# Passes of 4, 4, 3 and 3 tiles instead of 4, 3, 4 and 3 in a streaming encoder layer on eight cores

## The chip, the cores and the metric

The kernel runs on the 8 cores of one Trainium2 chip. Each core has TensorE (matrix multiplications into PSUM), VectorE, ScalarE, GpSimd and SyncE, which run their own instruction queues in order and meet at semaphores. The cores share no data here. The time of a run is that of its slowest core, in device microseconds; the kernel before took 666.76 us (median of 3 runs, 666.34 to 670.88).

## What is computed

One layer of a hybrid encoder, for a prompt of 2048 tokens and a sample of 64. The part that matters is the recurrent (SSD) branch: RMSNorm, a projection to x, B, C and dt, a causal convolution of four taps with SiLU, and a state that is carried from chunk to chunk:

```
h = rmsnorm(x, norm_w)
q, k, v, z_a, xbc, z_b, dt_raw, g_a, g_b = jnp.split(h @ w_in, split_points(SPLITS), axis=-1)
xbc = causal_conv(xpad, conv_w, conv_b)
xs, bm, cm = jnp.split(xbc, [D_SSD, D_SSD + N_GROUPS * D_STATE], axis=-1)
dt = jax.nn.softplus(dt_raw + dt_bias)
y, h_last = ssd_scan(xs, dt, a, bm, cm, h0)
```

Beside it stands an attention branch over a window of 128 tokens, and both are gated, projected and added to x. All is float32.

## The kernel before

Each core owns 256 tokens of the prompt and 8 of the sample. Its output needs the state that all earlier tokens leave, so each core also works through the 1792 tokens ahead of its own (masked where there are none): 14 tiles of 128 tokens, in four passes, the latest tokens first. `PASS_TILES` says how many tiles a pass takes. Pass 1 also projects the core's own tokens.

A pass is a run of steps, one per 128 channels: B0, B1, x0 to x7, and C0, C1 at the end of pass 1. In a step TensorE projects the pass's columns (`project`, L1667 to L1669: three matmuls for each of eight parts of the 1024 inputs, since both h and the weights are split into a high and a low part). A pass of 516 columns (4 tiles and 4 columns of lead) is projected in two pieces of 258, one of 388 columns (3 tiles) in one piece. ScalarE copies the result out of PSUM and starts the convolution (L838, L852), VectorE adds three taps (L1337), ScalarE applies SiLU (L861 to L864). Two steps later TensorE turns the tile (`turn`, L1843), VectorE weighs it with decays (`weigh_x`, L1351), and a step after that TensorE multiplies it into the state (`make_state`, L1856) and VectorE adds that (L1364). In each step ScalarE and VectorE also split the weights of three steps ahead (L741 and L1164).

Two other things are woven into the steps. The dt projection of a pass (`project_dt`, L1799 and L1800) comes behind x6 of the pass before it, for pass 2 behind C1; TensorE turns it (`turn_dt`, L1811), VectorE makes tables of it in two stages, and TensorE sums them (`cumulate`, L1820 and L1821) behind x0. And in each pass the next pass's h is made: VectorE scales x by the norm (`scale`, L1201, the first of two blocks in halves behind x1 and x2, the second behind x3), ScalarE takes the high part (`high_h`, L757), VectorE the low part (`low_h`, L1210, one block behind x4, one behind x5; in pass 1 all of it three steps later). The dt projection of the next pass waits for the second low part.

The norm of passes 2 to 4 comes from rows of x. In pass 1, GpSimd loads one tile of rows per step (`load_row`, L636), ScalarE squares it and sums each row (`square_row`, L745). When enough rows are there, GpSimd turns the sums into roots (`row_roots`, L643 to L647) and puts them on a diagonal (`spread_pass`, L652), and TensorE multiplies the diagonal by ones (`mean`, L1696), which gives the factor for each column. `ROW_GROUPS` sets which rows make the first batch: when step number `ROW_GROUPS[0]` of pass 1 comes up, counted from 0, GpSimd does `row_roots` for as many rows and then `spread_pass(2)`. TensorE does the two `mean` of pass 2 behind steps 5 and 6 of pass 1 (x3 and x4). What is queued behind them on TensorE is the rest of the pass.

The order is written out by hand for each engine. The core of GpSimd's:

```
for t in CONV_ORDER:
    if t in TAILED:
        keep_tails(t)
    if t[2] == 1:
        load_row(PASS_STEP[t] + 1)
        if PASS_STEP[t] == ROW_GROUPS[0]:
            row_roots(0, ROW_GROUPS[0])
            spread_pass(2)
```

Of the kernel before, what the change touches and what calls it, by code (L numbers as in the profile page):

```python
# [19 lines left out]
ALU = mybir.AluOpType  # L20
# [4 lines left out]
P = 128  # L25
# [23 lines left out]
PASS_TILES = {1: 4, 2: 3, 3: 4, 4: 3}  # L49
# [5 lines left out]
COLS_A, COLS_B = PASS_COLS[1], PASS_COLS[2]  # L55
# [20 lines left out]
C_IDENT, C_TRI, C_HEAD, C_MEAN, C_GROUP, C_ONES = (i * P for i in range(6))  # L76
C_SUM = 6 * P
# [6 lines left out]
ROW_GROUPS = (4, 6)  # L84
# [54 lines left out]
BLOCK_COLS = COLS_A // 2  # L139
# [14 lines left out]
def segments():  # L154

    order = [("v", 1, 0)]
    for t in STREAM[2:]:
        order.append(t)
        if t in DT_BEHIND:
            order.append(("dt", 0, DT_BEHIND[t]))  # L160
    out = []
    for t in order:
        kind, n, p = t
        if kind == "v":
            pieces = [("v", u, 2 * P) for u in range(UNITS)]
        elif kind == "k":
            pieces = [("o", 0, HO)]
        elif kind in ("dt", "B", "x"):
            if BUFFER[p] == "a":
                pieces = [("a", 0, COLS_A // 2), ("a", COLS_A // 2, COLS_A // 2)]  # L170
            else:
                pieces = [("b", 0, COLS_B)]
            if p == 1:
                pieces.append(("o", HALO, TAIL))
        elif kind == "C":
            pieces = [("o", HALO - LEAD, CONV_C)]
        else:
# [53 lines left out]
def build_program():  # L231
# [48 lines left out]
    words_a, hp_words = 2 * KT * COLS_A, 2 * KT * (COLS_A + COLS_B)  # L280
# [21 lines left out]
    w_dt_raw = sb("w_dt_raw", [P, KT, NH])  # L302
# [7 lines left out]
    parts = {"a": columns(hp, 0, COLS_A), "b": columns(hp, words_a, COLS_B), "o": (ho_hi, ho_lo)}  # L310
    wholes = {"a": columns(hp_f, 0, COLS_A), "b": columns(hp_f, words_a, COLS_B), "o": (ho_hi_f, ho_lo_f)}
# [27 lines left out]
    not_sink = words(a.take(2 * KT), 2, KT)  # L339

# [20 lines left out]
    dt_rows, zb_gate = words(at, COLS_A, rows=2 * NH), words(at, KT, DENSE)  # L361
# [15 lines left out]
    m_sq = zb_gate  # L377
# [16 lines left out]
    head_mean, all_mean = consts[:, C_HEAD:C_HEAD + P], consts[:, C_MEAN:C_MEAN + P]  # L394
    minus_half = consts[:, C_HALF:C_HALF + max(ROW_GROUPS)]
    group_mean, ones = consts[:, C_GROUP:C_GROUP + P], consts[:, C_ONES:C_ONES + P]
# [98 lines left out]
    with es, nc.Block() as block:  # L495
# [71 lines left out]
        def _(pool):  # L567
# [33 lines left out]
            def load_small():  # L601

                pool.dma_start(w_dt_raw[:, :, :].rearrange("p k n -> p (k n)"), w_dt_in).then_inc(M["w_dt_in"], 16)
# [69 lines left out]
            pool.wait_ge(M["consts_in"], 16)  # L673
            load_row(0)
# [51 lines left out]
        def _(act):  # L726
# [423 lines left out]
        def _(dve):  # L1150
# [496 lines left out]
        def _(pe):  # L1647
# [25 lines left out]
            def mean(b):  # L1673
                buffer, c, n, _ = BLOCKS[b]
                if b in IN_PSUM:
                    pe.wait_ge(S["squared"], b + 1)
                    for k in range(KT):
                        mm = pe.matmul(mean_place(b)[0], all_mean, worked(buffer, c, n, 1)[:, k, :],
                                       start=k == 0, stop=k == KT - 1)
# [18 lines left out]
                pe.matmul(mean_place(b)[0], all_mean, column_sums[:, b % 2, 0:n],  # L1698
# [368 lines left out]
def constants(core):  # L2067
# [6 lines left out]
    out[:, C_MEAN:C_MEAN + P] = 1.0 / D  # L2074
    out[:, C_GROUP:C_GROUP + P] = 2.0 / D
# [86 lines left out]
```

## Time and profile before

| | |
|---|---|
| median of 3 runs | 666.76 us |
| the profiled execution | 668.2 us |
| its span, slowest core (core 3) | 666.3 us |
| spans of the 8 cores | 659.3 to 666.3 us |
| TensorE busy | 610.4 us (92%) |
| VectorE busy | 441.1 us (66%) |
| ScalarE busy | 355.0 us (53%) |
| GpSimd busy | 74.2 us (11%) |

The profile is that of one execution, read on the slowest core, in microseconds from the start of its span. PE is TensorE, PEld its weight loads, DVE VectorE, ACT ScalarE, POOL GpSimd, SP SyncE; L1696 is line 1696 of the kernel before. A row of the timeline has the start, the length, the engine, the line, the output and inputs, and in brackets how long the engine had been idle and what released it. A row of the stretches has the start and end, the length, the busy time and number of instructions of PE, PEld, DVE, ACT and POOL, the granted clock of TensorE (1.00 is full speed), the busy share of the DMA engines and GB/s. A row of the waits has who waited for whom, the total in us, how many times, and the longest. Matmuls are pipelined, so one lasts longer than the distance to the next.

### The profile page before, as it was taken

Reading aid. Unit: us, or ns where it says so; the run is one execution under the profiler, and the core shown is the slowest. Engines: PE = TensorE matmul, PEld = TensorE weight load, DVE = VectorE, ACT = ScalarE, POOL = GpSimd, SP = SyncE. Lnnn points to the kernel's source line nnn. Section 1 sums busy time; section 2 is a strip of 40 time slices with the busy share of each in tenths; the row PEclk is TensorE's granted clock in tenths of the full one; section 3 lists DMA queues with packets and bytes.
Section 4 is the critical chain, followed back from the end, with each engine's and each line's share of the span. In section 5 each row is a group of like instructions: output and inputs, shape, how many; then the busy total and the mean of one; then the engine's idle time right before and its main releaser. Section 6 shows DMA issues by size and latency. Waiting matters only on the chain.

```text
span 666.3 us, 13144 instructions; the slowest of 8 cores (659.3 to 666.3 us)
## 1 busy us (share of the span) xinstructions
PE 610.4 (92%) x4508; PEld 584.5 (88%) x4508; DVE 441.1 (66%) x777; ACT 355.0 (53%) x643; POOL 74.2 (11%) x115
## 2 busy tenths in 40 slices
PE   6898988499999998879799999999997989999898
PEld 4797987489999998879699999899996979998897
DVE  2969889502655467568938795776789682657654
ACT  3558757622765465458435753584484433265432
POOL 0130024210103012400020002000011210100000
PEclk9999999789999999989999999999998987899989
DMA  7643673121433236223252322933342422348653
GB/s 212 195 133 126 187 209 98 32 64 32 128 96 119 78 96 200 85 74 106 74 151 74 87 73 75 229 113 94 106 150 63 135 90 93 108 148 244 202 159 127
DMA packets 30944, 81.07 MB, mean 122 GB/s; under 512 B 3232, under 2 KB 13344, under 8 KB 30880
## 3 DMA queue, kind: packets, MB, share of 16 engines
q1 hardware_dynamic: 27248, 67.60, 33.5%
q0 software_dynamic: 3632, 12.64, 7.3%
q8 instruction: 37, 0.61, 0.4%
q14 instruction: 27, 0.22, 0.1%
HBM read 77.23 MB, written 2.73 MB: 120 GB/s over the span
## 4 chain that ended last, share of the span: by engine, by line
PE 61%; DVE 15%; ACT 8%; issue 8%; DMA 6%; DVEq 1%; POOL 0%; ACTq 0%; SPq 0%; POOLq 0%
PE banks L1667 16%; PE banks L1668 15%; PE banks L1669 15%; DMA w_lo_f<-w_tiles 5%; DVE w_lo L1164 3%; DVE shared L1337 3%; PE banks L1856 2%; DVE hp_f L1201 2%; PE banks L1843 2%; ACT w_hi L741 2%; PE banks L1799 1%; DMA ho_hi_f<-x_t 1%; PE banks L1800 1%; ACT shared L803 1%; ACT shared L852 1%
## 5 line engine op out<-in xcount | busy, mean ns | idle before, releaser
L1667 PE MATMUL banks<-hp,w_hi 128*128 128x258 f32 (+2 forms) x544 | 166.9, 307 | 2.8 <-DVE w_lo L1164 2.8
L1337 DVE SCALAR_TENSOR_TENSOR shared<-shared,params_sb 128x385 f32<-128x385 f32 (+3 forms) x126 | 96.0, 762 | 106.6 <-POOL shared L575 59.5
L1668 PE MATMUL banks<-hp,w_hi 128*128 128x258 f32 (+2 forms) x544 | 163.5, 300 | 0.0
L1669 PE MATMUL banks<-hp,w_lo 128*128 128x258 f32 (+2 forms) x544 | 163.5, 300 | 0.0
L741 ACT ACTIVATE w_hi<-w_lo_f 128x1024 fp32r<-128x1024 f32 x110 | 115.5, 1051 | 89.6 <-DMA w_lo_f<-w_tiles 85.7
L1164 DVE TENSOR_TENSOR w_lo<-w_lo_f,w_hi 128x1024 fp32r<-128x1024 f32 x103 | 126.4, 1228 | 51.0 <-ACT w_hi L741 49.9
L1667 PE MATMUL banks<-ho_hi,w_hi 128*128 128x264 f32 (+3 forms) x432 | 133.1, 308 | 1.9 <-DVE shared L1233 1.0
L1668 PE MATMUL banks<-ho_lo,w_hi 128*128 128x264 f32 (+3 forms) x432 | 128.3, 297 | 0.0
L1669 PE MATMUL banks<-ho_hi,w_lo 128*128 128x264 f32 (+3 forms) x432 | 128.0, 296 | 0.0
L1667 PEld LDWEIGHTS banks<-hp,w_hi 128*128 128x128 f32 x544 | 103.3, 190 | 3.5 <-issue 3.2
L1668 PEld LDWEIGHTS banks<-hp,w_hi 128*128 128x128 f32 x544 | 103.2, 190 | 0.1
L1669 PEld LDWEIGHTS banks<-hp,w_lo 128*128 128x128 f32 x544 | 102.9, 189 | 0.0
L1667 PEld LDWEIGHTS banks<-ho_hi,w_hi 128*128 128x128 f32 x432 | 83.8, 194 | 5.7 <-issue 5.2
L1668 PEld LDWEIGHTS banks<-ho_lo,w_hi 128*128 128x128 f32 x432 | 83.7, 194 | 0.8 <-issue 0.5
L1669 PEld LDWEIGHTS banks<-ho_hi,w_lo 128*128 128x128 f32 x432 | 83.3, 193 | 0.0
L838 ACT ACTIVATE shared<-banks 128x258 f32<-128x258 f32 (+3 forms) x72 | 30.1, 420 | 76.3 <-PE banks L1669 76.3
L1667 PE MATMUL banks<-at_hi,w_hi 128*128 128x264 f32 x128 | 40.4, 316 | 1.1 <-DVE at_lo L1384 0.6
L1668 PE MATMUL banks<-at_lo,w_hi 128*128 128x264 f32 x128 | 39.3, 307 | 0.0
L1669 PE MATMUL banks<-at_hi,w_lo 128*128 128x264 f32 x128 | 39.3, 307 | 0.0
L852 ACT ACTIVATE shared<-shared,params_sb 128x385 f32<-128x385 f32 (+3 forms) x42 | 34.6, 823 | 8.4 <-ACT shared L838 7.2
L864 ACT ACTIVATE shared<-shared 128x512 f32<-128x512 f32 (+1 forms) x40 | 22.9, 571 | 18.1 <-DVE shared L1337 17.9
L1856 PE MATMUL banks<-shared 128*128 128x128 f32 x224 | 30.7, 277 | 0.0
(245 smaller groups left out, 901.6 us busy)
## 6 DMA issues: line engine op xcount, KB each, us to landing
w_lo_f<-w_tiles SPq DMA_DIRECT2D x110, 512.0 KB, 3.9
row_tile<-x_rows POOLq DMA_DIRECT2D x10, 512.0 KB, 3.8
hp_f<-x_t SPq DMA_DIRECT2D x2, 1032.0 KB, 14.0
hp_f<-x_t POOLq DMA_DIRECT2D x2, 1032.0 KB, 11.9
hp_f<-acs_dram POOLq DMA_DIRECT2D x2, 1024.0 KB, 13.5
hp_f<-x_t SPq DMA_DIRECT2D x2, 776.0 KB, 9.2
hp_f<-x_t POOLq DMA_DIRECT2D x2, 776.0 KB, 9.6
shared<-x_t SPq DMA_DIRECT2D x1, 1056.0 KB, 11.1
```

The source lines that it names most:

```text
L741: act.activation(w_hi[:, i % SLOTS, :, :], w_raw[:, i % SLOTS, :, :], ACT.Copy).then_inc(S["w_hi_ready"], 1)
L838: act.activation(pre[:, slot, at:at + n], bank_of(s)[:, 0:n], ACT.Copy).then_inc(S["act_emptied"], 1)
L852: act.activation(acc[:, i % 3, H0:at], pre[:, slot, H0:at], ACT.Identity, bias=conv_wb[:, c, TAPS:TAPS + 1], scale=conv_wb[:, c, H0:TAPS]) ...
L864: last = act.activation(acc[:, i % 3, LEAD:PASS_COLS[p]], acc[:, i % 3, LEAD:PASS_COLS[p]], ACT.Silu)
L1164: dve.tensor_tensor(w_lo[:, i % SLOTS, :, :], w_raw[:, i % SLOTS, :, :], w_hi[:, i % SLOTS, :, :].bitcast(FP32), ALU.subtract).then_inc(S[ ...
L1201: last = dve.scalar_tensor_tensor(h[:, k, :], x[:, k, :], params[:, A_NORM + k:A_NORM + k + 1], mean_place(b)[1], ALU.mult, ALU.mult)
L1337: ins = dve.scalar_tensor_tensor(acc[:, i % 3, H0:n], pre[:, slot, j:n - H0 + j], conv_wb[:, c, j:j + 1], acc[:, i % 3, H0:n], ALU.mult, A ...
L1667: pe.matmul(out, w_hi[:, w, k, :], hi[:, k, :], start=k == 0, stop=False)
L1668: pe.matmul(out, w_hi[:, w, k, :], lo[:, k, :], start=False, stop=False)
L1669: mm = pe.matmul(out, w_lo[:, w, k, :], hi[:, k, :], start=False, stop=k == KT - 1)
L1843: mm = pe.transpose(banks[:, 3, m * P:(m + 1) * P], acc[:, slot, LEAD + m * P:LEAD + (m + 1) * P], ident)
L1856: mm = pe.matmul(banks[:, 5 + i % 2, 0:P], b_tok[:, p % 2, m, g * P:(g + 1) * P], xw[:, i % 2, m, :], start=m == 0, stop=m == PASS_TILES[p ...
```

## The change

Passes 2 and 3 change places in width: pass 2 takes 4 tiles, pass 3 takes 3. Both h buffers get 516 columns. The first batch of row statistics has five rows in place of four, the second five in place of six. Scratch tiles move into regions that are idle when they are used: the row tile and the rows of sums into the attention's region, the raw dt weights into the state, the Newton scratch into attention's and the norm's tiles; three waits come with it. Two constant matrices (1/D and 2/D) give way to the ones, and their factors go into the activation's scale, the Newton step and the norm weights. The core of the diff (left out are places where only names follow):

```diff
-PASS_TILES = {1: 4, 2: 3, 3: 4, 4: 3}
+PASS_TILES = {1: 4, 2: 4, 3: 3, 4: 3}
...
-COLS_A, COLS_B = PASS_COLS[1], PASS_COLS[2]
+COLS = max(PASS_COLS.values())
...
-C_IDENT, C_TRI, C_HEAD, C_MEAN, C_GROUP, C_ONES = (i * P for i in range(6))
-C_SUM = 6 * P
+C_IDENT, C_TRI, C_HEAD, C_ONES = (i * P for i in range(4))
+C_SUM = 4 * P
...
-ROW_GROUPS = (4, 6)
+ROW_GROUPS = (5, 5)
...
-            if BUFFER[p] == "a":
-                pieces = [("a", 0, COLS_A // 2), ("a", COLS_A // 2, COLS_A // 2)]
+            if PASS_COLS[p] > BANK:
+                pieces = [(BUFFER[p], i * COLS // 2, COLS // 2) for i in range(2)]
             else:
-                pieces = [("b", 0, COLS_B)]
+                pieces = [(BUFFER[p], 0, PASS_COLS[p])]
...
-    words_a, hp_words = 2 * KT * COLS_A, 2 * KT * (COLS_A + COLS_B)
+    words_a, hp_words = 2 * KT * COLS, 2 * KT * 2 * COLS
...
-    row_tile, row_stats = sb("row_tile", [P, D]), sb("row_stats", [P, 4, len(ROW_ORDER)])
-    newton = sb("newton", [P, HO])
-    acs_rows = sb("acs_rows", [NH, DENSE])
+    row_stats = sb("row_stats", [P, 4, len(ROW_ORDER)])
...
-    w_dt_raw = sb("w_dt_raw", [P, KT, NH])
...
+    newton = words(a.take(BLOCK_COLS), BLOCK_COLS)
+    w_dt_raw = words(0, KT, NH, of=state)
...
+    row_tile, acs_rows = words(at + COLS, D), words(at + COLS + D, DENSE, rows=NH)
...
-                own(pool.tensor_scalar(t, t, 1.0, -3.0, ALU.mult, ALU.add))
+                own(pool.tensor_scalar(t, t, float(D), -3.0 * D, ALU.mult, ALU.add))
...
+            pool.wait_ge(S["weighed"], UNITS)
             load_row(0)
...
-                own(act.activation(out, psum, ACT.Ln, bias=eps))
+                own(act.activation(out, psum, ACT.Ln, bias=eps, scale=1.0 / D))
...
                 act.wait_ge(S["dt_turned"], PASSES)
+                act.wait_ge(M["acs_out"], 16)
...
-                own(dve.scalar_tensor_tensor(t, mean, EPS, t, ALU.add, ALU.mult))
-                dve.scalar_tensor_tensor(r, t, -3.0, r, ALU.add, ALU.mult).then_inc(S[ready], 1)
+                own(dve.scalar_tensor_tensor(t, total, count * EPS, t, ALU.add, ALU.mult))
+                dve.scalar_tensor_tensor(r, t, -3.0 * count, r, ALU.add, ALU.mult).then_inc(S[ready], 1)
...
-                        mm = pe.matmul(mean_place(b)[0], all_mean, worked(buffer, c, n, 1)[:, k, :],
+                        mm = pe.matmul(mean_place(b)[0], ones, worked(buffer, c, n, 1)[:, k, :],
```

On GpSimd, in pass 1: the three copies are the tails of a step (`keep_tails`), the DMA is the next step's row load, the rows on `row_stats` are `row_roots`, those into `column_sums` the spread for pass 2. Before, from the tails of step x2 on:

```order
L573 COPY tails<-shared 128x3
L574 COPY tails<-shared 128x3
L575 COPY shared<-params_sb 128x3
L636 DMA row_tile<-x_rows 128x1024
L643 TENSOR_SCALAR row_stats<-row_stats 128x4
L644 TENSOR_TENSOR row_stats<-row_stats,consts_sb 128x4
L645 TENSOR_TENSOR row_stats<-row_stats 128x4
L646 TENSOR_TENSOR row_stats<-row_stats 128x4
L647 TENSOR_SCALAR row_stats<-row_stats 128x4
L652 TENSOR_SCALAR column_sums<-consts_sb,row_stats 128x4
L652 TENSOR_SCALAR column_sums<-consts_sb,row_stats 128x128 x3
```

Now, from the row load of step x2 on (line numbers are one less):

```order
L635 DMA shared<-x_rows 128x1024
L572 COPY tails<-shared 128x3
L573 COPY tails<-shared 128x3
L574 COPY shared<-params_sb 128x3
L635 DMA shared<-x_rows 128x1024
L642 TENSOR_SCALAR row_stats<-row_stats 128x5
L643 TENSOR_TENSOR row_stats<-row_stats,consts_sb 128x5
L644 TENSOR_TENSOR row_stats<-row_stats 128x5
L645 TENSOR_TENSOR row_stats<-row_stats 128x5
L646 TENSOR_SCALAR row_stats<-row_stats 128x5
L651 TENSOR_SCALAR column_sums<-consts_sb,row_stats 128x4
L651 TENSOR_SCALAR column_sums<-consts_sb,row_stats 128x128 x4
```

The batch stands one step later, behind the tails of x3, and the spread has one operation more.

On TensorE, behind step x3 of pass 1: L1843 turns x1, L1856 adds x0 to the state, L1696 is the first `mean` of pass 2, and the matmuls behind it project x4.

```order
 L1843 MATMUL banks<-consts_sb,shared 128x128 x4
 L1856 MATMUL banks<-shared 128x128 x4
-L1696 MATMUL banks<-column_sums,consts_sb 128x194
+L1696 MATMUL banks<-column_sums,consts_sb 128x258
 L1667 MATMUL banks<-hp,w_hi 128x258
 L1668 MATMUL banks<-hp,w_hi 128x258
```

Here only the width changes, and the place stays.

On VectorE, in the three-tile pass that prepares another one, from x2 on: taps, a weighed x tile, a weight's low part, a quarter or half of the scaling, and the first low part of the next h. Before (pass 2):

```order
L1337 SCALAR_TENSOR_TENSOR shared<-shared,params_sb 128x385 x3
L1351 TENSOR_TENSOR shared<-banks,tables 128x384
L1164 TENSOR_TENSOR w_lo<-w_lo_f,w_hi 128x1024
L1201 SCALAR_TENSOR_TENSOR hp_f<-hp_f,params_sb,mean_sq 128x258 x4
L1337 SCALAR_TENSOR_TENSOR shared<-shared,params_sb 128x385 x3
L1351 TENSOR_TENSOR shared<-banks,tables 128x384
L1364 TENSOR_TENSOR state<-state,banks 128x128
L1164 TENSOR_TENSOR w_lo<-w_lo_f,w_hi 128x1024
L1201 SCALAR_TENSOR_TENSOR hp_f<-hp_f,params_sb,mean_sq 128x258 x8
```

Now (pass 3):

```order
L1337 SCALAR_TENSOR_TENSOR shared<-shared,params_sb 128x385 x3
L1351 TENSOR_TENSOR shared<-banks,tables 128x384
L1165 TENSOR_TENSOR w_lo<-w_lo_f,w_hi 128x1024
L1201 SCALAR_TENSOR_TENSOR hp_f<-hp_f,params_sb,mean_sq 128x194 x4
L1337 SCALAR_TENSOR_TENSOR shared<-shared,params_sb 128x385 x3
L1351 TENSOR_TENSOR shared<-banks,tables 128x384
L1364 TENSOR_TENSOR state<-state,banks 128x128
L1165 TENSOR_TENSOR w_lo<-w_lo_f,w_hi 128x1024
L1201 SCALAR_TENSOR_TENSOR hp_f<-hp_f,params_sb,mean_sq 128x194 x8
```

The order is the same; the scaling is 194 columns wide in place of 258.

## Rows read from the trace of the kernel before

**Rows 1.** Busy time by stretch, passes 1 to 3: length, then each engine's us.

```profile
149.00:254.00 105.00, 105.00 (x817) 104.46 (x816) 56.10 (x90) 56.91 (x107) 13.28 (x45) 1.00 0.31 92
...
271.50:338.60 67.10, 57.40 (x341) 54.72 (x339) 46.93 (x91) 36.03 (x54) 3.14 (x6) 0.97 0.24 72
338.60:411.80 73.20, 73.20 (x607) 72.03 (x606) 53.89 (x101) 41.06 (x64) 3.84 (x6) 1.00 0.33 95
```

**Rows 2.** Waits of TensorE in pass 2, then pass 4: us, times, longest.

```profile
PE banks L1820 <- DVE tables L1303: 4.2, 1, 4.2
PE banks L1843 <- DVE shared L1351: 3.1, 3, 1.4
PE banks L1799 <- DVE hp L1210: 2.5, 1, 2.5
...
PE banks L1843 <- DVE shared L1351: 1.5, 2, 1.2
PE banks L1820 <- DVE tables L1303: 0.8, 1, 0.8
```

**Rows 3.** Timeline of TensorE at the end of step x3, pass 1: start, us.

```profile
210.44 0.49 PE L1696 MATMUL banks<-column_sums,consts_sb 128*128 128x194 f32 x2
```

**Rows 4.** Timeline of GpSimd, steps x2 and x3 of pass 1, then pass 2.

```profile
203.84 0.53 POOL L636 DMA_DIRECT2D row_tile<-x_rows  x1 [1.99 <-ACT row_tile L745]
204.44 1.06 POOL L643 TENSOR_SCALAR row_stats<-row_stats 128x4 f32<-128x4 f32 x1
...
208.18 1.64 POOL L652 TENSOR_SCALAR column_sums<-consts_sb,row_stats 128x4 f32<-128x4 f32 x4 [0.24 <-POOL row_stats L647]
...
213.66 0.65 POOL L636 DMA_DIRECT2D row_tile<-x_rows  x1 [1.98 <-ACT row_tile L745]
...
272.81 2.06 POOL L652 TENSOR_SCALAR column_sums<-consts_sb,row_stats 128x4 f32<-128x4 f32 x5 [0.24 <-POOL row_stats L647]
```

**Rows 5.** Timeline of ScalarE in step x3 of pass 1.

```profile
212.91 0.18 ACT L745 ACTIVATION_READ_ACCUMULATOR row_tile<-row_tile 128x1 f32 x1
```

**Rows 6.** Instructions on row_stats: ns min/median/max.

```profile
L643 POOL TENSOR_SCALAR row_stats<-row_stats x2: 201/630/1058, 204.4 to 268.7; 128x4 f32<-128x4 f32 x1, 128x6 f32<-128x6 f32 x1
...
L647 POOL TENSOR_SCALAR row_stats<-row_stats x2: 202/730/1257, 207.7 to 271.3; 128x4 f32<-128x4 f32 x1, 128x6 f32<-128x6 f32 x1
```

**Rows 7.** All waits of TensorE, then stretches with the granted clock behind PEclk.

```profile
PE banks L1768 <- DVE shared L1262: 12.5, 4, 6.6
...
133.20:137.40 4.20, 4.20 (x20) 4.20 (x21) 1.30 (x2) 1.02 (x1) 0.00 (x0) 0.50 0.00 0
...
291.00:294.40 3.40, 3.40 (x13) 3.21 (x13) 2.97 (x7) 0.64 (x2) 0.00 (x0) 0.50 0.00 0
```

**Rows 8.** Timeline of TensorE: 258 and 328 columns of step B1, pass 1.

```profile
160.16 0.39 PE L1667 MATMUL banks<-hp,w_hi 128*128 128x258 f32 x1
...
166.03 0.31 PE L1667 MATMUL banks<-ho_hi,w_hi 128*128 128x328 f32 x1
```

**Rows 9.** Timeline of VectorE: scaling and low part, 194 and 258 columns wide.

```profile
249.94 2.73 DVE L1201 SCALAR_TENSOR_TENSOR hp_f<-hp_f,params_sb,mean_sq 128x194 f32<-128x194 f32 x8
...
260.64 1.77 DVE L1210 TENSOR_TENSOR hp<-hp_f,hp 128x1552 fp32r<-128x1552 f32 x1
...
314.82 3.27 DVE L1201 SCALAR_TENSOR_TENSOR hp_f<-hp_f,params_sb,mean_sq 128x258 f32<-128x258 f32 x8
...
321.78 2.30 DVE L1210 TENSOR_TENSOR hp<-hp_f,hp 128x2064 fp32r<-128x2064 f32 x1
```

**Rows 10.** Groups by line and shape: busy us, mean ns of one.

```profile
L1337 DVE SCALAR_TENSOR_TENSOR shared<-shared,params_sb 128x385 f32<-128x385 f32 x60 | 37.1, 619 | 28.5 <-ACT shared L852 24.3
...
L1337 DVE SCALAR_TENSOR_TENSOR shared<-shared,params_sb 128x513 f32<-128x513 f32 x30 | 22.6, 753 | 16.1 <-ACT shared L852 13.9
```

**Rows 11.** DMA issues: count, KB each, us to landing.

```profile
consts_sb<-consts SPq DMA_DIRECT2D x1, 412.5 KB, 8.9
```

**Rows 12.** Instructions on row_tile: ns min/median/max, first and last start.

```profile
L745 ACT ACTIVATE row_tile<-row_tile x10: 1042/1046/1060, 166.8 to 256.9; 128x1024 f32<-128x1024 f32 x10
```

More of the change, by code:

```diff
@@ L138 @@
                for i in range(2)]
[L139 removed]
+BLOCK_COLS = COLS // 2
 TILE_OF = {p: PASS_START[p] // P for p in PASS_TILES}
@@ L308, in columns @@
         return [of[:, at + i * KT * n:at + (i + 1) * KT * n].rearrange("p (k n) -> p k n", k=KT) for i in range(2)]
-    parts = {"a": columns(hp, 0, COLS_A), "b": columns(hp, words_a, COLS_B), "o": (ho_hi, ho_lo)}
-    wholes = {"a": columns(hp_f, 0, COLS_A), "b": columns(hp_f, words_a, COLS_B), "o": (ho_hi_f, ho_lo_f)}
+    parts = {"a": columns(hp, 0, COLS), "b": columns(hp, words_a, COLS), "o": (ho_hi, ho_lo)}
+    wholes = {"a": columns(hp_f, 0, COLS), "b": columns(hp_f, words_a, COLS), "o": (ho_hi_f, ho_lo_f)}
     at_raw = at_lo_f[:, :, :]
@@ L360, in build_program @@
     at = a.take(KT * DENSE)
-    dt_rows, zb_gate = words(at, COLS_A, rows=2 * NH), words(at, KT, DENSE)
+    dt_rows, zb_gate = words(at, COLS, rows=2 * NH), words(at, KT, DENSE)
+    row_tile, acs_rows = words(at + COLS, D), words(at + COLS + D, DENSE, rows=NH)
     dt_rows = {p: dt_rows if p > 1 else state[0:2 * NH, 0:WIDE] for p in PASS_TILES}
@@ L376, in build_program @@
     state_s = words(a.take(D), D, of=hp_f)
-    m_sq = zb_gate
+    m_sq, m_newton = zb_gate, spread[:, 0:DENSE]
     m_ms = words(a.take(2 * DENSE), 2, DENSE, of=hp_f)
@@ L393, in build_program @@
     ident, tri = consts[:, C_IDENT:C_IDENT + P], consts[:, C_TRI:C_TRI + P]
-    head_mean, all_mean = consts[:, C_HEAD:C_HEAD + P], consts[:, C_MEAN:C_MEAN + P]
+    head_mean, ones = consts[:, C_HEAD:C_HEAD + P], consts[:, C_ONES:C_ONES + P]
     minus_half = consts[:, C_HALF:C_HALF + max(ROW_GROUPS)]
-    group_mean, ones = consts[:, C_GROUP:C_GROUP + P], consts[:, C_ONES:C_ONES + P]
     add_parts = consts[0:2 * NH, C_SUM:C_SUM + NH]
@@ L601, in load_small @@
             def load_small():
-                pool.dma_start(w_dt_raw[:, :, :].rearrange("p k n -> p (k n)"), w_dt_in).then_inc(M["w_dt_in"], 16)
+                pool.dma_start(state[:, 0:KT * NH], w_dt_in).then_inc(M["w_dt_in"], 16)
                 pool.dma_start(v_win[0:CHUNK, UNITS - 1, :], cached_v).then_inc(M["cached_v_in"], 16)
@@ L992, in y_roots @@
                 act.wait_ge(S["y_mean_made"], KT)
-                own(act.activation(m_ms, banks[:, 6:8, 0:DENSE], ACT.Ln, bias=eps))
+                own(act.activation(m_ms, banks[:, 6:8, 0:DENSE], ACT.Ln, bias=eps, scale=2.0 / D))
                 act.activation(m_ms, m_ms, ACT.Exp, scale=-0.5).then_inc(S["y_root"], 1)
@@ L1177, in sum_squares, with refine @@
                                   AX.X, ALU.add).then_inc(S["summed"], 1)
-            def refine(r, mean, ready):
-                t = newton[:, 0:r.shape[1]]
+            def refine(r, total, count, t, ready):
                 own(dve.tensor_tensor(t, r, r, ALU.mult))
-                own(dve.scalar_tensor_tensor(t, mean, EPS, t, ALU.add, ALU.mult))
-                dve.scalar_tensor_tensor(r, t, -3.0, r, ALU.add, ALU.mult).then_inc(S[ready], 1)
+                own(dve.scalar_tensor_tensor(t, total, count * EPS, t, ALU.add, ALU.mult))
+                dve.scalar_tensor_tensor(r, t, -3.0 * count, r, ALU.add, ALU.mult).then_inc(S[ready], 1)
             def rstd(b):
                 dve.wait_ge(S["root_made"], b + 1)
-                mean, r = mean_place(b)
-                refine(r, mean, "rstd_made")
+                total, r = mean_place(b)
+                refine(r, total, D, newton[:, 0:r.shape[1]], "rstd_made")
             def scale(b, ks=range(KT)):
@@ L1508, in _ @@
             dve.wait_ge(M["params_in"], 16)
-            for at, n, factor in ((A_NORM, KT, -0.5), (A_QW, 1, -0.5 * HEAD ** -0.5), (A_KW, 1, -0.5), (A_SSDN, KT, -0.5)):
+            for at, n, factor in ((A_NORM, KT, -0.5 / D), (A_QW, 1, -0.5 * HEAD ** -0.5), (A_KW, 1, -0.5), (A_SSDN, KT, -1.0 / D)):
                 v = params[:, at:at + n]
@@ L1697, in mean @@
                     return
-                pe.matmul(mean_place(b)[0], all_mean, column_sums[:, b % 2, 0:n],
+                pe.matmul(mean_place(b)[0], ones, column_sums[:, b % 2, 0:n],
                           start=True, stop=True).then_inc(S["mean_made"], 1)
@@ L1951, in y_mean @@
                 pe.wait_ge(S["y_squared"], f + 1)
-                pe.matmul(banks[:, 6 + g, 0:DENSE], group_mean, m_sq[:, f, :], start=f % 4 == 0, stop=f % 4 == 3)\
+                pe.matmul(banks[:, 6 + g, 0:DENSE], ones, m_sq[:, f, :], start=f % 4 == 0, stop=f % 4 == 3)\
                     .then_inc(S["y_mean_made"], 1)
```

4 lines of the change are left out of this document (1 added, 3 removed).

## The prediction

> **What bounds the kernel now.** I read the views in this order: the stretches by pass, the waits of TensorE in each pass, the timelines around the places that the diff touches, and the stretches with the granted clock. In pass 1 TensorE is busy for all of its 105.0 us, while VectorE works 56.1 us and GpSimd 13.3 us; pass 3 (four tiles before) is as dense, 73.2 of 73.2 us; pass 2 (three tiles) is busy for 57.4 of 67.1 us [rows 1]. So TensorE sets the time, and where it waits in pass 2 it waits for VectorE: 4.2 us once for the decay tables ahead of the cumulative sums (L1820), 3.1 us in three waits for a weighed x tile (L1843), 2.5 us once for the low part of the next pass's h, behind which the dt projection L1799 is queued. Pass 4, three tiles too but with no next pass to prepare, waits 1.5 and 0.8 us at the same kinds of place [rows 2]. The reader is to see two things there: a microsecond that TensorE loses in passes 1 and 3 is lost to the whole, and a three-tile pass that has to prepare a four-tile one is VectorE's.
>
> **The forecast's first term: a new wait in pass 1.** The row statistics feed the spread that TensorE multiplies in L1696. Their group for pass 2 grows from four rows to five, and the test that starts `row_roots` and `spread_pass(2)` moves with it, from step x2 of pass 1 (step 4) to x3 (step 5). The multiplication stays where it was, behind step x3's projection. Before, it began at 210.44 [rows 3] and the spread was done at 208.18 + 1.64 = 209.82 [rows 4], a margin of 0.6 us against a step of about 11. Now the start has to be worked out in step x3. ScalarE's sum of row 5 ends at 212.91 + 0.18 = 213.09 [rows 5]. GpSimd then issues the next row's load, 213.66 + 0.65 = 214.31 [rows 4], and only then the five operations on the statistics. In x2 these and their gaps took from 204.44 to 208.18, 3.74 us, with 0.07 us between the load's end and them [rows 4]. The spread has five operations in place of four; five took 2.06 us in the later batch [rows 4]. Sum: 214.31 + 0.07 + 3.74 + 2.06 = 220.18, which is 9.7 us behind 210.44. The ends: L643 took 1.06 us here and 0.20 us in the later batch, L647 0.20 here and 1.26 there [rows 6], so 9.7 - 0.9 = 8.8 and 9.7 + 1.1 = 10.8. I take 9.7, since VectorE stands at the same place of its step in x3 as in x2.
>
> The Trainium skill has a rule for these two durations: in "SBUF — State Buffer", section "Who interferes with whom", GpSimd's reads and a VectorE instruction with two SBUF inputs shut each other out for a whole instruction. By that rule all five operations would take the short time if VectorE were idle, and the wait would be near its lower end, 8.8; it isn't idle in x3, so the trace's 1.06 us beside the taps agrees with the rule and with 9.7.
>
> Behind the waiting multiplication on TensorE stands the projection of x4, and with it all of pass 1; ScalarE's evacuations, VectorE's taps and GpSimd's tails wait for that. TensorE had no wait in pass 1 to give back, so I count the 9.7 us in full.
>
> **Second term: the clock behind that wait.** TensorE's longest wait before is 6.6 us (L1768, in attention) [rows 7]. Behind it the granted clock was 0.50 (1.2 GHz, of the two levels 1.2 and 2.4 GHz) for 4.2 us of work with 20 matmuls [rows 7]. At full clock, 48 matmuls of 258 columns took 166.03 - 160.16 = 5.87 us, 0.122 each [rows 8], so those 20 were worth 2.4 us and 1.8 were lost. Behind the 4.2 us wait of pass 2 the clock was down for 3.4 us with 13 matmuls [rows 2, 7]; half of that is 1.7. For a wait of 9.7 us I take 1.9, with 1.3 and 2.5 as ends.
>
> **Third term: passes 2 and 3 trade widths.** Projections, turns and state products are the same in number and shape over both passes, so TensorE's own work cancels, and only the waits change. Before they cost 4.2 + 3.1 + 2.5 = 9.8 us [rows 2], and 1.7 for the clock behind the first: 11.5. After:
>
> - Into pass 2: VectorE's last low part before the dt projection is now 2.30 instead of 1.77 us [rows 9], and nothing covers it: 0.5, and 0.1 from the one before it. 0.6.
> - The decay tables: a four-tile step is 1.6 us longer on TensorE ((73.2 - 57.4)/10) [rows 1]; two steps stand between the dt turn and L1820, so TensorE arrives 3.2 later. VectorE's chain to the tables has two sets of three taps in it, each 753 instead of 619 ns [rows 10]: 0.8, and 0.1 for ScalarE's wider tap. The wait becomes 4.2 - 3.2 + 0.9 = 1.9. Waits of 2.5 left the clock up on this core, so no clock term. The ends are 0 and 4.2.
> - The rest of pass 2 is a four-tile pass that prepares a three-tile one, as pass 3 was: no wait.
> - Pass 3, three tiles preparing three: 0.8 at its tables as in pass 4 [rows 2]. In its x steps VectorE is spared two sets of eight scalings (3.27 to 2.73) and two low parts (2.30 to 1.77) [rows 9], 2.1 us in all. Taken off pass 2's 3.1 + 2.5 = 5.6 this leaves 3.5. Counted by work instead, from pass 4's 1.5 with none of it to 5.6 with 11.1 us of it, 9.0 us gives 4.8. I take 4.2; the ends are pass 4's 1.5 and pass 2's 5.6.
>
> That is 0.6 + 1.9 + 0.8 + 4.2 = 7.5, against 11.5: a gain of 4.0. With all the good ends (0.6 + 0 + 0.8 + 1.5 = 2.9) it is 8.6. With all the bad ones (0.6 + 4.2 + 0.8 + 5.6, and the clock's 1.7 as before, 12.9) it is a loss of 1.4.
>
> **What costs nothing, and its cover.** The constants shrink from 825 to 568 columns, 412.5 to 284 KB; they land 8.9 us after issue [rows 11] beside the first block of x, for which the kernel's first work waits. Between 0 and 1.0 us; I take 0.3. The first row load now waits for the last attention product, ahead of pass 1; its row is squared at 166.8 [rows 12], so the load has the 17.8 us of pass 1 ahead of that. On GpSimd only the tails of step B0 are queued behind it, and these wait for that step's projection. Without that cover pass 1's rows would all come later by what the load does. `zb_silu` in pass 4 waits for a small DMA issued in pass 2, with all of pass 3 between. The loads of pass 2's x are a third larger, but go out in attention, with most of pass 1 ahead of their use. Pass 3's loads are a quarter smaller. The factors moved from the constants into Ln, Newton step and weights change no shape. The second group of rows has five columns for six.
>
> **Sum.** The profiled execution took 668.2 us (span 666.3 and 1.9 around it). 668.2 + 9.7 + 1.9 - 4.0 - 0.3 = 675.5. The median of the runs, 666.8, lies 1.4 below that execution, so 674.1 for the median.
>
> **Rivals.**
>
> - *The passes balance better than that.* If VectorE keeps up in pass 3 as it does in pass 4, and the tables are in time, the good ends give 8.6: 668.2 + 9.7 + 1.9 - 8.6 - 0.3 - 1.4 = 669.5. For it speaks that VectorE works 46.9 of pass 2's 67.1 us only [rows 1]; against it, that TensorE's waits there lie just where scaling and low parts stand.
> - *Faster: the spread isn't late.* If GpSimd had it before 210.44, both first terms vanish: 668.2 - 4.0 - 0.3 - 1.4 = 662.5, and 657.9 with the good ends. It decides at row 5: that row would have to be summed a step earlier, and the order of ScalarE and GpSimd doesn't show that. This is also the case in which the change does just what it says.
> - *The shorter waits cost the clock as well.* If the waits of about 2 us at the tables and at pass 3's dt projection each lower the clock on the core that ends last, 1.7 apiece [rows 7], with pass 3 at its bad end: 674.1 + 3.4 + 1.4 = 678.9. The waits of 2.5 without a fall speak against it.
>
> **How the numbers follow.** The forecast has 0.58, better balance 0.27, faster 0.04, the clock 0.11. The likeliest time is 674.1. The range runs from the balanced case, 669.5, to 679.0, the clock case; beyond lie the fast case and the tails of these two. One per cent is about what a measurement of this kernel can tell from no change; slower by more means over 673.4. The forecast's own range, 671 to 677, lies about two thirds above that: 0.39, and with the clock case 0.50. The balanced case and the rest of the forecast are within 1%: 0.46. Faster by over 1% is 0.04.
>
> **What would show it.** In the profile of the changed kernel: L1696's first matmul pair in pass 1 with some 9.7 us of idle ahead of it, released by GpSimd's spread; PEclk at 0.50 behind it for about 4 us; pass 2 with one wait of about 2 us at the cumulative sums and none later; pass 3 with VectorE's waits at L1843 and L1799 of about 4 us in all. The forecast is wrong if the pair starts without a wait, or if passes 2 and 3 together lose less than 3 or more than 10 us to VectorE.

## The result

The changed kernel took 678.78 us (median of 5 runs), the kernel before 670.51 in the runs beside it. One of the five, at 703.18 us, fell into a slower state, as executions of the kernel before at times do too (696.45 us beside the experiments); the medians count such executions, the ratios don't. The ratio is 1.0135, with a 95% interval of 1.0088 to 1.0182, which is 9 us, from 5.9 to 12.2. Timed once more, beside the experiments below, the ratio was 1.0139 (1.0064 to 1.0214). The forecast was 674.1 in place of 678.8: the kernel before had its median at 670.5 in the larger set of runs, 3.7 over the 666.8 that the forecast started from, and the change cost 8.3 by the medians where 7.3 were forecast. The last figure looks close, but a step of its third term was wrong.

| profiled execution | before (core 3) | changed (core 6) |
|---|---|---|
| span of the slowest core | 666.3 us | 675.3 us |
| start, up to the first projection of pass 1 | 149.1 | 149.9 |
| pass 1, up to pass 2's dt projection | 119.6 | 133.3 |
| from there to pass 3's dt projection | 61.8 | 70.9 |
| from there to pass 4's dt projection | 72.5 | 64.8 |
| pass 4, up to the first za projection | 66.4 | 64.2 |
| the rest | 197.0 | 192.2 |

Pass 1 got 13.7 us longer. The three stretches behind it, 200.7 us before and 199.9 now, gave back 0.8 between these two cores. Averaged over the eight cores it was 3.0 (202.1 to 199.1), because not every core lost the clock there, as shown below. Start and rest differ from core to core within one execution (the rest took 186.3 to 197.0 us on the changed kernel's eight cores), so the argument goes by the four stretches in the middle. These are the changed kernel's rows for them, busy time by stretch, columns as in [rows 1] (the same cuts as in the table, so not the windows of [rows 1]):

```profile
149.90:283.20 133.30, 118.86 (x895) 117.01 (x894) 70.44 (x104) 67.53 (x123) 20.53 (x57) 0.96 0.30 96
283.20:354.10 70.90, 68.84 (x549) 67.63 (x549) 48.55 (x91) 36.73 (x60) 4.51 (x9) 0.95 0.19 62
354.10:418.90 64.80, 60.29 (x386) 57.27 (x386) 50.49 (x101) 38.56 (x57) 4.25 (x6) 1.00 0.35 114
418.90:483.10 64.20, 61.28 (x378) 58.87 (x378) 43.47 (x88) 36.08 (x53) 4.04 (x4) 1.00 0.46 125
```

Column four is TensorE's busy time. In pass 1, dense before, it leaves 14.4 us open; its granted clock is 0.96 there and 0.95 in the next stretch.

**The wait in pass 1.** TensorE's timeline at the end of step x3 (L1843, L1856 and the first mean) and GpSimd's from the row load of x3 on, core 6; the answer to [rows 3] and [rows 4]:

```profile
210.26 0.27 PE L1843 MATMUL banks<-consts_sb,shared 128*128 128x128 f32 x1
210.37 1.06 PE L1856 MATMUL banks<-shared 128*128 128x128 f32 x8
221.32 1.20 PE L1696 MATMUL banks<-column_sums,consts_sb 128*128 128x258 f32 x2 [9.89 <-POOL column_sums L651]
```

```profile
214.47 0.53 POOL L635 DMA_DIRECT2D shared<-x_rows  x1 [1.98 <-ACT shared L745]
215.08 1.07 POOL L642 TENSOR_SCALAR row_stats<-row_stats 128x5 f32<-128x5 f32 x1
216.30 1.21 POOL L643 TENSOR_TENSOR row_stats<-row_stats,consts_sb 128x5 f32<-128x5 f32 x1
217.65 0.42 POOL L644 TENSOR_TENSOR row_stats<-row_stats 128x5 f32<-128x5 f32 x1
218.21 0.20 POOL L645 TENSOR_TENSOR row_stats<-row_stats 128x5 f32<-128x5 f32 x1
218.57 0.20 POOL L646 TENSOR_SCALAR row_stats<-row_stats 128x5 f32<-128x5 f32 x1 [0.16 <-POOL row_stats L645]
219.01 2.06 POOL L651 TENSOR_SCALAR column_sums<-consts_sb,row_stats 128x4 f32<-128x4 f32 x5 [0.24 <-POOL row_stats L646]
```

TensorE stands for 9.89 us. The batch begins at once behind the row load and ends at 221.07: what is late is its start, which hangs on row 5, not its length.

**The clock.** Stretches with TensorE's granted clock (column nine), core 6: behind that wait, behind the wait for the dt projection of pass 2, and behind the one for the decay tables; the answer to [rows 7]:

```profile
221.40:226.40 5.00, 5.00 (x21) 4.82 (x22) 0.00 (x0) 0.00 (x0) 0.00 (x0) 0.50 0.00 0
...
284.40:287.80 3.40, 3.40 (x19) 2.70 (x17) 2.54 (x5) 0.38 (x1) 2.71 (x7) 0.50 0.00 0
...
311.70:315.10 3.40, 3.40 (x18) 3.40 (x17) 2.77 (x8) 0.00 (x0) 0.00 (x0) 0.50 0.02 5
```

The waits themselves, for pass 1 up to the dt projection, then passes 2, 3 and 4, as in [rows 2]:

```profile
PE banks L1696 <- POOL column_sums L651: 9.9, 1, 9.9
PE banks L1843 <- DVE shared L1351: 2.3, 2, 1.2
PE banks L1799 <- DVE hp L1210: 2.2, 1, 2.2
...
PE banks L1820 <- DVE tables L1303: 2.1, 1, 2.1
...
PE banks L1799 <- DVE hp L1210: 2.0, 1, 2.0
PE banks L1843 <- DVE shared L1351: 1.7, 2, 1.1
PE banks L1820 <- DVE tables L1303: 0.8, 1, 0.8
...
PE banks L1843 <- DVE shared L1351: 1.9, 2, 1.1
PE banks L1820 <- DVE tables L1303: 1.1, 1, 1.1
```

So two waits of 2.2 and 2.1 us each had half clock (1.2 GHz) behind them on the core that ended last. All eight cores show these two waits at the same length, but the clock did not fall on all: the stretch between the dt projections of passes 2 and 3 took 70.9 us on cores 2, 3, 5, 6 and 7 and 67.8 or 67.9 on cores 0, 1 and 4. The difference, 3.1, is what the two falls cost. On cores 2 and 7 it fell once more, behind the 2.0 us wait in pass 3, and pass 4 took 65.7 us in place of 64.2.

### The profile page after: what moved, and what is told of

Its sections match the earlier page's. It is cut to its first block, busy times and chain, and to the rows that moved or that the text cites. A ratio compares the mean times of both kernels' runs of the same rounds, so it can differ in the third digit from the quotient of the medians.

```text
span 675.3 us, 13146 instructions; the slowest of 8 cores (666.9 to 675.3 us)
## 1 busy us (share of the span) xinstructions
PE 610.4 (90%) x4508; PEld 583.9 (86%) x4508; DVE 442.3 (65%) x777; ACT 355.1 (53%) x643; POOL 74.1 (11%) x115
## 4 chain that ended last, share of the span: by engine, by line
PE 61%; DVE 15%; issue 9%; ACT 8%; DMA 5%; POOL 1%; DVEq 0%; ACTq 0%; POOLq 0%; SPq 0%
PE banks L1667 16%; PE banks L1668 16%; PE banks L1669 16%; DMA w_lo_f<-w_tiles 4%; DVE w_lo L1165 3%; DVE shared L1337 3%; PE banks L1856 2%; DVE hp_f L1201 2%; PE banks L1843 1%; PE banks L1799 1%; DMA ho_hi_f<-x_t 1%; PE banks L1800 1%; ACT shared L803 1%; ACT w_hi L741 1%; DVE shared L1351 1%
## 5 line engine op out<-in xcount | busy, mean ns | idle before, releaser
L1667 PEld LDWEIGHTS banks<-hp,w_hi 128*128 128x128 f32 x544 | 104.5, 192 | 1.7 <-issue 1.4
L1668 PEld LDWEIGHTS banks<-hp,w_hi 128*128 128x128 f32 x544 | 104.4, 192 | 0.1
L1667 PE MATMUL banks<-at_hi,w_hi 128*128 128x264 f32 x128 | 38.7, 303 | 1.2 <-DVE shared L1502 0.6
L1669 PE MATMUL banks<-at_hi,w_lo 128*128 128x264 f32 x128 | 37.7, 294 | 0.0
L1668 PE MATMUL banks<-at_lo,w_hi 128*128 128x264 f32 x128 | 37.7, 294 | 0.0
L1856 PE MATMUL banks<-shared 128*128 128x128 f32 x224 | 30.7, 277 | 0.0
## 6 DMA issues: line engine op xcount, KB each, us to landing
hp_f<-acs_dram POOLq DMA_DIRECT2D x2, 1024.0 KB, 13.7
```

The source lines that it names most:

```text
L1667: pe.matmul(out, w_hi[:, w, k, :], hi[:, k, :], start=k == 0, stop=False)
L1668: pe.matmul(out, w_hi[:, w, k, :], lo[:, k, :], start=False, stop=False)
L1669: mm = pe.matmul(out, w_lo[:, w, k, :], hi[:, k, :], start=False, stop=k == KT - 1)
L1856: mm = pe.matmul(banks[:, 5 + i % 2, 0:P], b_tok[:, p % 2, m, g * P:(g + 1) * P], xw[:, i % 2, m, :], start=m == 0, stop=m == PASS_TILES[p ...
```

## The experiments

**The means one step later.** The wait goes if TensorE asks later.

```diff
-                if next_block(NEXT_MEAN, t):
+                if t == ("x", 4, 1):
+                    for b in PASS_BLOCKS[2]:
+                        mean(b)
+                elif p > 1 and next_block(NEXT_MEAN, t):
                     mean(next_block(NEXT_MEAN, t))
```

> The changed kernel with both means of pass 2 moved behind step x4's projection on TensorE, one step later, so that the spread should be there when TensorE comes to them (spread done at about 220.2 us, x4's projection at about 220.3). First theory (the late spread and the clock behind it are the cost of the change; the trade of widths is a small gain): no wait at the mean in pass 1, the stretch from the first projection of pass 1 to pass 2's dt projection goes from 133.3 us back to about 121 (119.6 before the change), and the whole is some 12 us under the changed kernel, at 0.990 to 0.998 of the kernel before. Second theory (the trade of passes 2 and 3 is what costs, and the wait in pass 1 only takes the place of waits further on): the time stays above the kernel before, 1.005 or more, with the 12 us coming back as waits of TensorE in pass 2. Third theory (shared scratch tiles or the smaller constants cost it): no change from 1.0135.

Measured: 670.95 us, 0.9994 of the kernel before (0.9963 to 1.0025). TensorE's timeline behind x4, core 6, with no wait ahead of the means, and the four stretches:

```profile
220.66 1.06 PE L1856 MATMUL banks<-shared 128*128 128x128 f32 x8
221.55 1.04 PE L1696 MATMUL banks<-column_sums,consts_sb 128*128 128x258 f32 x4
```

```profile
149.50:270.40 120.90, 116.36 (x894) 114.79 (x894) 70.48 (x105) 67.67 (x123) 20.57 (x58) 1.00 0.34 106
270.40:341.20 70.80, 68.74 (x548) 67.53 (x549) 48.53 (x91) 36.66 (x60) 4.47 (x9) 0.95 0.20 62
341.20:406.10 64.90, 60.36 (x387) 57.35 (x386) 50.53 (x101) 38.62 (x57) 4.25 (x6) 1.00 0.38 114
406.10:473.40 67.30, 64.37 (x377) 61.29 (x378) 43.57 (x88) 36.18 (x53) 4.04 (x4) 0.95 0.43 119
```

Pass 1 fell by 12.4 us, and nothing of it came back as a wait in pass 2: this place made the kernel slower. But the trade of widths was to bring a gain over the kernel before, and in the time none shows: 0.990 to 0.998 was expected, and 0.9994 came. Pass 2 stays at 70.8, and pass 4 shows a low clock too: over the eight cores, pass 2's dt projection to the end of pass 4 takes 201.5 us on average, against 202.1 before. How much these stretches give back changes from one execution to the next with the number of falls: with the new widths they averaged 199.1 in the changed kernel's profile and 198.8 and 199.9 in the two with work in the long wait below, with the old ones 202.1 to 202.7 in three profiles.

**Five rows alone.** The kernel before with one number changed.

```diff
-ROW_GROUPS = (4, 6)
+ROW_GROUPS = (5, 5)
```

> The kernel before with one edit: the first batch of row statistics takes five rows in place of four. First theory: the wait in pass 1 is there as in the changed kernel, about 9.4 us by GpSimd's spread, with some 2.5 us of low clock behind it, so about 12 us over the kernel before: 1.016 to 1.020, which is more than the whole change costs, because the trade of widths isn't there to give a part back. Second and third theory: within 0.3 per cent of the kernel before.

Measured: 683.81 us, 1.0195 (1.016 to 1.023), more than the whole change, though the two intervals meet. The waits of pass 1, core 0, and the stretch:

```profile
PE banks L1696 <- POOL column_sums L652: 9.5, 1, 9.5
PE banks L1843 <- DVE shared L1351: 1.8, 2, 1.1
PE banks L1799 <- DVE hp L1210: 1.7, 1, 1.7
```

```profile
151.10:281.80 130.70, 117.75 (x895) 116.13 (x894) 68.34 (x105) 65.36 (x121) 19.07 (x57) 0.96 0.33 100
```

The second and third theory fall here: one number, with the old widths and the old scratch tiles, brings the wait. The last two waits of this row, 1.8 and 1.7, are those of the old widths; the changed kernel has 2.3 and 2.2 there.

**Scratch tiles and constants alone.** The changed kernel with the tiles and rows of before.

```diff
-PASS_TILES = {1: 4, 2: 4, 3: 3, 4: 3}
+PASS_TILES = {1: 4, 2: 3, 3: 4, 4: 3}
...
-ROW_GROUPS = (5, 5)
+ROW_GROUPS = (4, 6)
```

> The changed kernel with the widths and the batch of rows set back to those of before (4, 3, 4, 3 tiles; four rows first): what is left of the change is the shared scratch tiles, their waits, and the two constant matrices less. First theory: 0.998 to 1.001 of the kernel before, with the constants landing up to 1 us earlier. Third theory (this part costs the 8 us): about 1.012.

Measured: 671.1 us, 0.9999 (0.9974 to 1.0025). The shared regions and the two waits that the diff adds cost nothing that shows, and the smaller constants bring nothing: they took 9.5 us to land in the changed kernel's profile and 7.5 in this one, against 8.9 before [rows 11].

**Work in the wait.** TensorE multiplies the identity while it waits in pass 1, into columns that nothing reads.

```diff
+                if t == ("x", 3, 1):
+                    for _ in range(84):
+                        pe.matmul(banks[:, 7, 3 * P:4 * P], ident, ident, start=True, stop=True)
                 if next_block(NEXT_MEAN, t):
```

> The changed kernel with 84 matmuls of 128 by 128 put on TensorE ahead of the mean that waits in pass 1 (their result, in a free part of a bank, is used by nothing), so that TensorE works while it waits. If the low clock behind the wait costs about 2.5 us, the stretch from pass 1's first projection to pass 2's dt projection goes from 133.3 to about 131 us and the whole is 2 to 2.5 us under the changed kernel, 1.010 of the kernel before. If the low clock costs nothing there (something else hides it), the stretch stays at 133.3 and the ratio at 1.0135; if the added matmuls last longer than the wait, it gets longer.

Measured: 689.41 us, 1.0258 (1.0219 to 1.0296), and 139.7 us for the stretch. I had made the filling too long: each product is two matmuls, and the 84 lasted 18.76 us. It can still be read. A wait of 18.76 in place of 9.9 makes 133.3 + 8.9 = 142.2; 139.7 is 2.5 less, with the clock at 1.00 (core 0):

```profile
150.70:290.40 139.70, 135.06 (x1062) 133.50 (x1061) 70.51 (x105) 67.64 (x123) 20.60 (x58) 1.00 0.29 92
```

With a better number:

```diff
-                    for _ in range(84):
+                    for _ in range(44):
```

> As e4_busy_wait, with 44 idle matmuls (9.8 us at 0.22 each) in place of 84, which is as long as the wait of 9.9 in pass 1. If the low clock behind that wait costs 2.5 us: no clock of 0.50 there, and the stretch from pass 1's first projection to pass 2's dt projection is 130.6 to 131.1 us, against 133.3 in the changed kernel. If the 44 matmuls cost their own time and the clock nothing: 133.3 or more.

Measured in one execution: 131.0 or 131.1 us on all eight cores, in place of 133.3 (the median of the changed kernel's cores, which had 132.4 to 133.6). The stretch of pass 1 on core 0, and a part right behind the means:

```profile
149.50:280.60 131.10, 126.38 (x982) 124.65 (x982) 70.43 (x104) 67.55 (x123) 20.53 (x58) 1.00 0.32 97
```

```profile
221.00:226.00 5.00, 5.00 (x40) 4.95 (x41) 0.00 (x0) 1.32 (x4) 0.00 (x0) 1.00 0.00 0
```

TensorE comes to the means no earlier, 71.5 us behind the first projection against 71.4; the clock stays up, and 2.3 us of the stretch are gone. In 5 us TensorE now does 40 matmuls, where it did 21. The time of this one execution, 679.97 us against 669.99 for the kernel before beside it, is too little to show that gain.

**The changed kernel again**, as it is, on the chip of the next three.

> The changed kernel once more, as the base on the same chip for the three kernels beside it. First theory: 1.010 to 1.016 of the kernel before, with the stretch from the first projection of pass 1 to pass 2's dt projection at 133 us on all cores, and the one from there to pass 3's dt projection at 67.8 on cores without a low clock and 70.9 on the others.

Measured: 680.67 us, 1.0139 (1.0064 to 1.0214). Averaged over the cores, its spans are 672.9 us against 661.7 for the kernel before on the same chip, 11.2 more; the sum of the stretches in the profiles of before and after, averaged over the cores, makes 10.7. On its cores 0 to 3 pass 1 took 132.5 to 133.5 us and pass 2 70.9 on all four, so wait and falls are there again.

**Work in the short waits.** On top of the means one step later:

```diff
+            def fill_wait(n):
+                for _ in range(n):
+                    pe.matmul(banks[:, 7, 3 * P:4 * P], ident, ident, start=True, stop=True)
+
             def project_dt(p, pieces=None):
 
+                fill_wait({2: 8, 4: 8}.get(p, 0))
                 t = ("dt", 0, p)
...
+                fill_wait({2: 8, 4: 4}.get(p, 0))
                 pe.wait_ge(S["dt_scaled"], p)
```

> The kernel with the means one step later (e1_means_later), with idle matmuls of 128 by 128 whose result is used by nothing put on TensorE in the four short waits: eight ahead of the dt projections of passes 2 and 4, eight and four ahead of the cumulative sums of these passes. One takes 0.22 us, so eight stay within a wait of 2.2. If the low clock behind the short waits is what takes the gain of the trade of widths away: no clock of 0.50 in passes 2 to 4, the stretch between the dt projections of passes 2 and 3 goes from 70.9 to 67.8 us on all cores, pass 4 from 65.8 to 64.2, the cores' mean span falls by 3 to 5 us and the whole to about 0.994 of the kernel before. If the low clock has another cause than the waits (heat, a neighbour core), 70.9 stays and the ratio is that of e1_means_later, 0.999.

Measured: 665.39 us, 0.996 (0.993 to 0.9991). The stretches on core 0:

```profile
267.50:335.30 67.80, 67.53 (x564) 66.93 (x565) 48.54 (x91) 36.66 (x60) 4.50 (x9) 1.00 0.21 64
335.30:400.20 64.90, 62.19 (x403) 59.17 (x402) 50.52 (x101) 38.74 (x57) 4.25 (x6) 1.00 0.37 114
400.20:464.30 64.10, 62.05 (x384) 59.67 (x385) 43.45 (x88) 36.07 (x53) 4.05 (x4) 1.00 0.45 125
```

All eight cores have 67.8 or 67.9 in pass 2 and 64.1 or 64.2 in pass 4, where the core shown above had 70.8 and 67.3. VectorE's work and TensorE's own are unchanged; useless matmuls in the waits, 28 products in all, save 4.7 us per core on average (201.5 to 196.8). So the low clock there comes from the short waits, and not from heat or a neighbour; the changed kernel on the same chip, without the filling, had 70.9 in pass 2. In the times, 2.3 us of it arrive (0.9994 to 0.996, each uncertain by 0.3 per cent). In this profile the rest behind pass 4 averaged 195.1 us, against 191.8 with the means one step later; why is open, and with it what became of the other 2.4 us.

**The low part first.** Also on top of the means one step later, on VectorE:

```diff
+                if next_block(NEXT_LOW, t):
+                    low_h(next_block(NEXT_LOW, t))
                 low_w(AT[t] + AHEAD)
...
-                if next_block(NEXT_LOW, t):
-                    low_h(next_block(NEXT_LOW, t))
```

> The kernel with the means one step later (e1_means_later), and on VectorE the low part of the next pass's h ahead of the step's weight low part (1.2 us) instead of behind it. The wait of TensorE at the dt projections of passes 2 and 4 should go from 2.2 and 2.0 us to about 1.1 and 0.9. If a shorter wait leaves the clock up, the low clock behind these two goes too (1.5 us in pass 2), and the stretches are 0.6 to 2.7 us shorter in pass 2 with its entry: the whole 2 to 4 us under e1_means_later, 0.995 of the kernel before. If the weights' low part then comes too late, TensorE waits 1.2 us for it at a projection three steps on, and nothing is won.

Measured: 664.47 us, 0.9914 (0.9878 to 0.9949), better than the 0.995 expected. Waits of passes 2 to 4 with the dt projections, core 0:

```profile
PE banks L1843 <- DVE shared L1351: 4.7, 5, 1.2
PE banks L1820 <- DVE tables L1303: 3.9, 3, 2.1
PE banks L1799 <- DVE hp L1210: 1.9, 2, 1.1
```

The two waits at L1799 are down to 1.9 us together, no new wait for a weight appears, and behind these two no core's clock fell. Behind the 2.1 us at pass 2's tables it still did, on five of the eight cores, and on core 1 behind 1.1 us at the tables of pass 4.

**Both together**, with the filling cut to what the low part leaves of the waits.

```diff
-                fill_wait({2: 8, 4: 8}.get(p, 0))
+                fill_wait({2: 4, 4: 4}.get(p, 0))
```

> Both edits (the low part first and idle matmuls in what is left of the waits, four ahead of the dt projections), the best version so far if each does what it should: 0.990 to 0.993 of the kernel before. If the two overlap wholly, the better of e6_fill_short and e7_low_first.

Measured: 664.01 us, 0.992 (0.9891 to 0.995); no better in time than the low part alone, but all cores now have the same passes, without a fall of the clock. And the same two edits on the kernel before, with fillings to fit its own waits:

```diff
+                fill_wait({2: 2, 3: 4}.get(p, 0))
                 t = ("dt", 0, p)
...
+                fill_wait({2: 16, 4: 3}.get(p, 0))
                 pe.wait_ge(S["dt_scaled"], p)
```

> The kernel before (4, 3, 4 and 3 tiles) with the two edits of e8_low_and_fill: the low part of the next h ahead of the weight's, and idle matmuls in the waits (two ahead of the dt projection of pass 2, four ahead of that of pass 3, sixteen and three ahead of the cumulative sums of passes 2 and 4). It says what the trade of widths is worth once no short wait costs the clock. If it is worth the 4.0 us that the prediction gave it less the 1.7 of clock and the waits on the low part that the edits take from the old order as well: from pass 2's dt projection to the end of pass 4 this takes 198.0 to 199.0 us, against 195.7 in e8_low_and_fill, and the whole is 0.995 to 0.998 of the kernel before, 2 to 3 us over e8_low_and_fill. If the trade is worth nothing: 195.7 here too and 0.992.

Measured: 664.1 us, 0.9918 (0.9889 to 0.9947). The sum of the four stretches, with each engine's busy time, first with the trade of widths (core 6), then without (core 2):

```profile
sum 315.20, PE 307.99 PEld 300.49 DVE 212.92 ACT 178.99 POOL 33.09; mean PE 77.00 PEld 75.12 DVE 53.23 ACT 44.75 POOL 8.27
```

```profile
sum 316.40, PE 308.64 PEld 301.52 DVE 212.80 ACT 179.43 POOL 31.98; mean PE 77.16 PEld 75.38 DVE 53.20 ACT 44.86 POOL 7.99
```

From pass 2's dt projection on, the trade is worth 198.0 - 195.7 = 2.3 us, as the expectation's first case had it; but pass 1 takes 119.6 with it and 118.4 without. What is left is 1.2 us of 664, and the times don't show it: the 0.995 to 0.998 of that first case missed, and 0.9918 is what the second gave. Both kernels beat the two that were compared, and the trade is not the reason.

## Why the prediction came out as it did

**The first term held.** A wait of 9.7 us was forecast, and 9.9 came, at the place named and released by the spread. The experiments show its cause from two sides: with five rows alone it is there (9.5), and with the means one step later it is gone. The Trainium skill's rule from "SBUF — State Buffer", section "Who interferes with whom", fits again: L642 took 1.07 us while VectorE's taps ran and L645 and L646 0.20 each when it was done with the step.

**The second term was too small.** For the clock behind that wait 1.9 us were taken; it came to 2.3 with the wait filled to its length and 2.5 by the sum on the longer filling, the upper end of the range given.

**The third term failed, at one step: "Waits of 2.5 left the clock up on this core, so no clock term."** In the main the third rival, with a chance of 0.11, happened: the waits at the dt projection and at the tables of pass 2 lowered the clock, and cost 3.1 us on five cores, the last one among them. The place differs from the rival's: the dt projection is that of pass 2, at the end of pass 1, and not the one in pass 3, behind which the clock fell on cores 2 and 7 alone. Nor was pass 3 at its bad end. That the rival's 678.9 is the measured 678.8 is luck, as its starting point was 3.7 too low. The mistake was to read one core. All eight cores of the kernel before have that 2.5 us wait ahead of pass 3; on cores 0, 3 and 5 pass 3 then took 72.5 us, on the others 73.7 to 75.2. Here are stretches with the granted clock right behind that wait in the kernel before, first on core 3, which was read, then on core 6, which was not:

```profile
330.40:333.70 3.30, 3.27 (x28) 3.04 (x29) 3.09 (x6) 0.38 (x1) 0.00 (x0) 1.00 0.00 0
```

```profile
330.90:334.20 3.30, 3.27 (x16) 2.65 (x17) 3.09 (x6) 0.00 (x0) 0.00 (x0) 0.50 0.00 0
```

With the time being the slowest core's, a fall that hits five cores of eight counts nearly in full.

**The rest of the third term.** The entry to pass 2 cost 1.0 instead of 0.6 (2.3 + 2.2 against 1.8 + 1.7): the earlier low part delays its turn by as much as the last one delays the dt projection. The tables took 2.1 instead of 1.9, and pass 3 waited 4.5 instead of 5.0. Pass 4 waits 3.0 in place of 2.3 [rows 2], which the sum had left out. In all: a gain of 4.0 was forecast, entry included; on the core that ended last the three stretches gave 0.8, on average over the cores 3.0, and the entry took 1.0.

**The fourth term**, 0.3 for the constants, is too small to be seen, and the edits that were to cost nothing cost nothing that a ratio of 0.9974 to 1.0025 can show.

**The whole.** By the stretches of the two profiled cores the passes cost 12.9 us: 9.9 for the wait, 2.3 to 2.5 for the clock, 1.0 for the entry, less 0.8, and 0.3 to 0.5 that I have not placed. Start and rest of these two cores took back 4.0. In its rest, core 3 of the kernel before had two stretches at a granted clock of 0.81, and core 6 of the changed kernel had none:

```profile
529.70:544.80 15.10, 15.10 (x114) 13.14 (x113) 12.87 (x22) 5.73 (x15) 3.54 (x2) 0.81 0.29 97
635.40:650.50 15.10, 15.10 (x113) 15.10 (x113) 7.14 (x13) 4.88 (x7) 0.00 (x0) 0.81 0.52 160
```

TensorE is busy all through them, so at 1.00 they would be some 5.7 us shorter (an estimate: 0.19 of 30.2 us); that this is the change's doing is not shown. That the medians moved by 8.3 only, near to the 7.3 of the forecast, is therefore in part luck.

## What to carry to other kernels

When a batch grows by one, its start moves to its last input: ask which engine waits for the result at a fixed place in its own order, and move that place along. A short wait on TensorE is priced with the clock behind it, and whether the clock falls there is read on all cores, since the slowest sets the time. Where a wait can't be removed, matmuls of no use can fill it, as long as they end with it; here that shortened the stretches by more than it showed in the time.

## What had not been expected of the hardware

Of waits that agree to 0.1 us on eight cores of one execution, at 2.1 to 2.5 us, some lowered the clock and some did not. Behind the 1.1 us at the dt projections, with the low part first, none did; yet with the means one step later it fell on cores 2, 6 and 7 behind 1.1 us at the tables of pass 4, 2.3 us behind another wait of 0.7. Core 6, the two waits and the stretch behind them:

```profile
PE banks L1820 <- DVE tables L1303: 1.1, 1, 1.1
PE banks L1843 <- DVE shared L1351: 0.7, 1, 0.7
...
434.60:438.00 3.40, 3.40 (x12) 3.40 (x13) 3.08 (x7) 1.60 (x3) 0.00 (x0) 0.50 0.18 72
```

What decides between the cores was not tried.

The rows show a third value of the granted clock besides 1.00 and 0.50. With the means one step later, core 6 ended last with a rest of 197.1 us and had three such stretches in it; core 5 had none, and 189.4. But core 7 had the same three with a rest of 192.6, and core 0 of the changed kernel had 197.0 with none, so they don't settle the rest by themselves. Two of core 6's, columns as above:

```profile
529.60:544.80 15.20, 15.20 (x115) 13.29 (x114) 12.85 (x18) 6.00 (x8) 2.72 (x2) 0.82 0.41 137
...
628.80:644.00 15.20, 15.20 (x115) 15.20 (x114) 11.96 (x22) 6.62 (x11) 0.00 (x0) 0.82 0.51 169
```

They came in pairs of neighbouring cores at nearly the same moment, in some kernels' profiles and not in others'. Most lie behind pass 4, but not all: with the means one step later, cores 2 and 3 had 5.3 us of it in pass 1.
